# First projection: the transfers that swap blocks of queries and keys are issued by ACT instead of SP

## The chip, the cores and the metric

The kernel runs on one core of a Trainium2 chip. Its engines are TensorE (PE, matmuls), VectorE (DVE), the scalar engine (ACT), GpSimd (POOL) and the sync engine (SP), which only issues DMA transfers here. ACT and POOL can issue transfers too. Each engine runs its own program in order and waits for the others at semaphores. The metric is the device time of one execution in microseconds (us).

## The reference

The reference is one block of a diffusion transformer over 1024 latent tokens with 256 context tokens and a width of 1024. Its first step normalises and modulates all tokens and multiplies them by one large matrix `w_in`; what comes out is cut into inputs for a state-space mixer, for windowed attention (queries, keys, values) and for gates. The queries and keys of the latent tokens are turned by an angle that depends on the position:

```python
def apply_rope(x, cos, sin):
    x1, x2, x3, x4 = jnp.split(x, 4, axis=-1)
    rot = jnp.concatenate([-x2, x1, -x4, x3], -1)
    return x * cos + rot * sin
...
    z, xbc, dtr, q, k, v, g = split_projection(h @ w_in)
    q = apply_rope(q.reshape(b, L, ATTN_Q_HEADS, ATTN_HEAD_DIM), cos, sin)
    k = apply_rope(k.reshape(b, L, ATTN_KV_HEADS, ATTN_HEAD_DIM), cos, sin)
```

A head has 64 channels, so each quarter has 16. After it come the scan, attention, the two output projections, a residual step and 16 expert networks, all in float32.

## The kernel before

**Where the change sits.** The stages run one after another. The change is in the first projection, `project_f_stage`, about 81 to 748 us of the span. It makes the feature-major part of `h @ w_in` in blocks of 128 features, numbered f: 24 blocks for the convolution (0 to 23), 10 for queries and keys (24 to 33, called cycles n = 0 to 9 here; 8 of queries, 2 of keys), and 16 for the gates (34 to 49). One block is one *product* on TensorE.

**A product.** Matmuls at full float32 precision are made of three passes at a reduced format: weights and tokens are each split into a high part (a rounded copy) and a low part (the rest), and hi x hi, hi x lo and lo x hi are summed. A product is 48 matmuls of 512 columns (8 slices of the width, 3 passes, 2 halves of the latent tokens). The two key blocks have the context tokens too, 24 more of 256 columns. For each block the weights go this way: SP loads them to `w_raw` (L418, L433), ACT casts them to `w_hi` (L529), VectorE subtracts to get `w_lo` (L610), then TensorE may start. All of these have two buffers, taken in turn.

**A cycle of queries and keys.** With the block on partitions, a head's quarters are runs of 16 partitions, and turning needs each pair of neighbouring runs exchanged. No compute engine moves data across partitions here, so transfers do it. In cycle n:

- ACT copies the product of block 24 + n from PSUM to `f_out` (`evacuate`, L561; for keys also L560). This waits for the product and for `qk_lo` of cycle n - 2, which frees the buffer.
- Eight transfers of 16 partitions each copy `f_out` to `t_out` with neighbouring runs exchanged (`swap_halves`, L411 and L412, 64 KB each). They wait for the copy, and for the rotation of cycle n - 2.
- ACT casts the turned block of cycle n - 1 to `qk_hi` (`keep_hi`, L575), then casts the weights of block 24 + n + 2 (`split_hi`, L529).
- VectorE makes the `w_lo` of block 24 + n + 2 (`split_lo`, L610), then turns block 24 + n once its swap has landed (`rotate_in`, L629, L630, L633; here called the rotation), then makes `qk_lo` of cycle n - 1 (`keep_lo`, L650).
- POOL issues the stores of `qk_hi` and `qk_lo` (L713).

The copy of cycle n + 1 waits for the `qk_lo` at the end of cycle n, so the cycle closes in itself.

**What sets the order.** Each engine's program is written out by hand in this order. On SP, `swap_halves(n)` stands right ahead of the weight load of block 24 + n + 4, which waits for the `w_lo` of block 24 + n + 2 (it frees the buffer). The gates follow: ACT takes a sigmoid of each product (L569) and SP stores it (L423), while VectorE and POOL also compute part of the modulation (L671, L727).

Of the kernel before, what the change touches and what calls it, by code (L numbers as in the profile page):

```python
# [23 lines left out]
P = 128  # L24
# [3 lines left out]
CTX = 256  # L28
TOK = CTX + SEQ
# [100 lines left out]
def own(stack, nc, name, shape, dtype=F32):  # L130
    return stack.enter_context(nc.sbuf_tensor(name, shape, dtype))
# [190 lines left out]
def project_f_stage(s, cond_cols, mod, hi, lo, first, ahead, xbcF, xbcT, qkH, qkL, gF):  # L322
# [3 lines left out]
    NX, NQK, NG = CONV_CH // P, (QH + KVH) * HD // P, 2 * D // P  # L326
# [3 lines left out]
    with ExitStack() as st:  # L330
# [8 lines left out]
        wide = own(st, nc, "f_out", [P, 2, TOK])  # L339
        zeros = own(st, nc, "f_zeros", [P, BLANK])  # L340
        turned = own(st, nc, "t_out", [P, 2, TOK])
# [14 lines left out]
        used, acc_free = s.sem("f_w_used"), s.sem("f_acc_free")  # L356
# [8 lines left out]
        rot_step, swapped_in = s.sem("f_rot_step"), [s.sem(f"f_swapped_in{b}") for b in range(2)]  # L365
# [3 lines left out]
        turned_out = [s.sem(f"f_turned_out{b}") for b in range(2)]  # L369
# [10 lines left out]
        NT = NXS + GROUPS  # L380
# [8 lines left out]
        with nc.Block() as block:  # L389

            @block.sync
            def _(sp):
                sp.dma_start(squares[:], s.squares.rearrange("p (a q) -> p a q", q=P)[:, 0:1, :]).then_inc(tables_in, 16)
                sp.dma_start(taps[:], s.x["taps"]).then_inc(taps_in, 16)
                sp.dma_start(cos[:], s.cosine).then_inc(turns_in, 16)
                sp.dma_start(sin[:], s.sine).then_inc(turns_in, 16)
                sp.dma_start(cond[:], cond_cols).then_inc(cond_in, 16)
                with sp.Fori(1, NX // 2) as i:
                    for b in range(2):
                        sp.wait_ge(w_free, 2 * i + (b + 1))  # L400
                        sp.dma_start(w[:, b], wv[:, :, ds(2 * P * i + (XBC0 + P * b), P)]).then_inc(w_in[b], 16)

                def swap_halves(n):
                    b = n % 2
                    sp.wait_ge(acc_free, NX + n + 3)
                    if n < 2:
                        sp.wait_ge(turned_out[b], 8 * NT + 16)
                    else:
                        sp.wait_ge(rot_step, 2 * n - 2)
                    for a in range(0, P, 32):  # L410
                        sp.dma_start(turned[a:a + 16, b, CTX:TOK], wide[a + 16:a + 32, b, CTX:TOK]).then_inc(swapped_in[b], 16)  # L411
                        sp.dma_start(turned[a + 16:a + 32, b, CTX:TOK], wide[a:a + 16, b, CTX:TOK]).then_inc(swapped_in[b], 16)  # L412

                for n in range(NQK):
                    if n >= 4:
                        swap_halves(n - 4)
                    sp.wait_ge(w_free, NX + n + 1)
                    sp.dma_start(w[:, n % 2], wv[:, :, Q0 + P * n:Q0 + P * n + P]).then_inc(w_in[n % 2], 16)  # L418

                def store_gate(n):  # L420
                    f, row = NX + NQK + n, n * P
                    sp.wait_ge(acc_free, f + 3)
                    sp.dma_start(gF[row:row + P, :], wide[:, n % 2, CTX:TOK]).then_inc(gate_out[n % 2], 16)  # L423

                def store_rest(c):
                    sp.wait_ge(ada_made, c + 1)
                    sp.dma_start(mod[:, (2 + c) * D:(3 + c) * D], ada_row).then_inc(ada_out, 16)

                for n in range(NG):
                    if n < 4:  # L430
                        swap_halves(NQK + n - 4)
                    sp.wait_ge(w_free, NX + NQK + n + 1)
                    sp.dma_start(w[:, n % 2], wv[:, :, G0 + P * n:G0 + P * n + P]).then_inc(w_in[n % 2], 16)  # L433
                    if n >= 3:
                        store_gate(n - 3)
                    if n - 4 in SUM_AFTER:
                        store_rest(SUM_AFTER[n - 4])
                ahead.load(s, sp)
                for n in range(NG - 3, NG):
                    store_gate(n)  # L440
                    if n == NG - 1:
                        for c in range(REST):
                            if c not in [SUM_AFTER[k] for k in SUM_AFTER if k + 4 < NG]:
                                store_rest(c)
# [75 lines left out]
            def _(act):  # L520
# [5 lines left out]
                def split_hi(f, b, turn):  # L526
                    act.wait_ge(w_in[b], 16 * turn + 16)
                    act.wait_ge(used, f + 1)
                    nc.scalar.copy(whi[:, b], w[:, b]).then_inc(hi_made, 1)  # L529

                def turned_copy(f, b, turn):
                    act.wait_ge(tp_full, f + 1)
                    act.wait_ge(turned_out[b], 16 * turn + 16)
                    nc.scalar.copy(turned[:, b, 0:CTX], cxt[:, b, CTX:2 * CTX]).then_inc(ctx_turned, 1)
                    nc.scalar.copy(turned[:, b, CTX:TOK], tp[:]).then_inc(tp_free, 1)

                def evacuate(f, b, kind, turn, within):
                    act.wait_ge(used, f + 3)
                    if kind == "xbc":
                        latents_only = isinstance(f, int) and f >= NT  # L540
                        act.wait_ge(conv_step, CS * f + CS)
                        if not latents_only:
                            nc.scalar.copy(padded[:, b, 2:2 + CTX], cxt[:, b, 0:CTX])
                        nc.scalar.copy(padded[:, b, 6 + CTX:6 + CTX + SEQ], lat[:, b, :]).then_inc(acc_free, 1)
                        if not isinstance(f, int) or 0 < f <= NT:
                            turned_copy(f - 1, 1 - b, turn - (1 - b))
                        if isinstance(f, int) and f >= NXS + 2:
                            act.wait_ge(wide_out[b], 16 * (turn - NXS // 2))
                        act.wait_ge(conv_step, CS * f + 3 * CS)
                        if not latents_only:  # L550
                            nc.scalar.activation(wide[:, b, 0:CTX], conv[:, b, 0:CTX], ACT.Silu, bias=tap[:, b, CONV_W:CS])
                        nc.scalar.activation(wide[:, b, CTX:TOK], conv[:, b, 4 + CTX:W_OUT], ACT.Silu,
                                             bias=tap[:, b, CONV_W:CS]).then_inc(wide_made, 1)
                    elif kind in ("q", "k"):
                        if within < 2:
                            act.wait_ge(wide_out[b], 16 * (NX - NXS) // 2)
                        else:
                            act.wait_ge(qk_lo_made, within - 1)
                        if kind == "k":
                            nc.scalar.copy(wide[:, b, 0:CTX], cxt[:, b, 0:CTX])  # L560
                        nc.scalar.copy(wide[:, b, CTX:TOK], lat[:, b, :]).then_inc(acc_free, 1)  # L561
                    else:
                        act.wait_ge(qk_lo_made, NQK - 1 + b)
                        if isinstance(turn, int):
                            if turn > (NX + NQK) // 2:
                                act.wait_ge(gate_out[b], 16 * (turn - (NX + NQK) // 2))
                        else:
                            act.wait_ge(gate_out[b], 16 * turn - 16 * ((NX + NQK) // 2))
                        nc.scalar.activation(wide[:, b, CTX:TOK], lat[:, b, :], ACT.Sigmoid).then_inc(acc_free, 1)  # L569

                def keep_hi(n):
                    b, a = n % 2, CTX if n < NQ else 0
                    act.wait_ge(rot_step, 2 * n + 2)
                    act.wait_ge(qk_out[b], 32 * (n // 2))
                    nc.scalar.copy(qhi[:, b, a:TOK], wide[:, b, a:TOK]).then_inc(qk_hi_made, 1)  # L575

                def step(f, b, kind, turn, within):
                    split_hi(f + 1, 1 - b, turn + b)
                    evacuate(f, b, kind, turn, within)
# [6 lines left out]
                    step(f, f % 2, "xbc", f // 2, f)  # L586
                split_hi(NX + 1, 1, NX // 2)
                evacuate(NX, 0, "q", NX // 2, 0)
                for n in range(1, NQK):
                    step(NX + n, n % 2, "q" if n < NQ else "k", (NX + n) // 2, n)  # L590
                    keep_hi(n - 1)
                step(NX + NQK, 0, "gate", (NX + NQK) // 2, 0)
                keep_hi(NQK - 1)
# [2439 lines left out]
```

## Time and profile before

| what | us |
|---|---|
| median of 3 runs | 2726.47 (2726.16 to 2729.87) |
| the profiled execution, its own time | 2728.03 |
| its span | 2726.4 |
| PE busy in the span | 2425.6 (89%) |
| DVE busy | 1710.5 (63%) |
| ACT busy | 1090.6 (40%) |

The span is the time from the first to the last instruction of the profiled execution. Busy time counts compute only; a transfer's issue is not in it, but it has its own rows with the time from the start to the end of the issue, under the name of the engine with a q (SPq, ACTq). Idle time in brackets behind a row stands ahead of that instruction, with what ended it. A row's name is what is written, an arrow, and what is read; `w_raw`, `w_hi`, `w_lo`, `f_out`, `t_out`, `qk_hi` and `qk_lo` are the tensors named above, `f_lat` is the product in PSUM.

### The profile page before, as it was taken

What the parts mean: (1) busy time and instruction counts of PE and PEld (TensorE: products, weight loads), DVE (VectorE), ACT (ScalarE), POOL (GpSimd) and SP (SyncE); (2) the same over time, 40 slices, a digit from 0 to 9 for tenths busy, and PEclk for the clock granted to TensorE, in tenths of its full rate; (3) what the DMA queues carried; (4) which work ended last, traced back from release to release, by engine and by line L of the source; (5) the groups of instructions that cost most, each with busy time, mean ns of one, the idle gap of its engine ahead of it and who ended that gap; (6) DMA issues with size and microseconds to landing.
All of it is one profiled execution on the core that took longest, in us unless ns stands there. A gap on an engine that the chain in (4) does not pass through costs nothing. (4 is left out here: it accounts for less than half of the span.)

```text
span 2726.4 us, 32819 instructions
## 1 busy us (share of the span) xinstructions
PE 2425.6 (89%) x12804; PEld 1983.2 (73%) x12804; DVE 1710.5 (63%) x1827; ACT 1090.6 (40%) x1363; POOL 484.0 (18%) x385
## 2 busy tenths in 40 slices
PE   7899999989989996894999969999872899999993
PEld 2788888777788885673666659999661788888882
DVE  5555555444234773783565557674666699999996
ACT  3333332221123111551333454442432577777772
POOL 0000000021003432894000000000343011111112
PEclk8899999999999998996999979999895899999996
DMA  5222234576336865976444269978435699999994
GB/s 217 76 77 79 77 125 108 154 233 224 120 114 211 293 250 175 319 264 171 64 75 99 64 186 263 265 212 226 156 116 224 254 381 404 401 400 397 396 382 139
DMA packets 360756, 572.02 MB, mean 210 GB/s; under 512 B 25014, under 2 KB 269206, under 8 KB 337258
## 3 DMA queue, kind: packets, MB, share of 16 engines
q1 hardware_dynamic: 331610, 464.93, 51.2%
q0 software_dynamic: 23376, 97.36, 11.1%
q10 hardware_dynamic: 5632, 7.87, 1.0%
q8 instruction: 90, 1.47, 0.2%
q14 instruction: 48, 0.39, 0.0%
HBM read 460.09 MB, written 104.49 MB: 207 GB/s over the span
## 5 line engine op out<-in xcount | busy, mean ns | idle before, releaser
L2653 DVE TENSOR_TENSOR e_wlo<-e_w,e_whi 128x2048 fp32r<-128x2048 f32 x188 | 425.4, 2289 | 42.4 <-ACT e_whi L2602 41.1
L2602 ACT CAST e_whi<-e_w 128x2048 fp32r<-128x2048 f32 x192 | 365.3, 1909 | 124.0 <-PE e_gu L2779 83.0
L459 PE MATMUL f_lat<-h_hi,w_hi 128*128 128x512 f32 x800 | 255.1, 400 | 20.5 <-DVE w_lo L610 20.5
L459 PE MATMUL f_lat<-h_lo,w_hi 128*128 128x512 f32 x800 | 252.0, 396 | 0.0
L459 PE MATMUL f_lat<-h_hi,w_lo 128*128 128x512 f32 x800 | 251.9, 396 | 0.0
L2113 PE MATMUL b_acc<-b_hi,b_whi 128*128 128x256 f32 x768 | 219.1, 285 | 7.2 <-issue 7.2
L2113 PE MATMUL b_acc<-b_hi,b_wlo 128*128 128x256 f32 x768 | 218.4, 284 | 0.0
L2113 PE MATMUL b_acc<-b_lo,b_whi 128*128 128x256 f32 x768 | 218.4, 284 | 0.0
L459 PEld LDWEIGHTS f_lat<-h_hi,w_hi 128*128 128x128 f32 x800 | 138.1, 189 | 52.3 <-DVE w_lo L610 20.9
L459 PEld LDWEIGHTS f_lat<-h_lo,w_hi 128*128 128x128 f32 x800 | 140.7, 189 | 30.1
L459 PEld LDWEIGHTS f_lat<-h_hi,w_lo 128*128 128x128 f32 x800 | 140.5, 189 | 30.0
L610 DVE TENSOR_TENSOR w_lo<-w_raw,w_hi 128x1024 fp32r<-128x1024 f32 x50 | 61.1, 1224 | 158.3 <-ACT w_hi L529 158.3
L1778 DVE CUSTOM_DVE_ANT_0 a_masked<-a_a_ps,a_mask 128x640 f32<-128x640 f32 x128 | 105.4, 824 | 81.3 <-PE a_a_ps L1669 77.5
L1696 PE MATMUL a_c_ps<-a_prob,a_v 128*128 128x512 f32 x304 | 155.5, 595 | 0.0
L2113 PEld LDWEIGHTS b_acc<-b_hi,b_whi 128*128 128x128 f32 x768 | 148.6, 194 | 7.6 <-issue 7.6
L1735 ACT ACTIVATE a_prob<-a_b_ps 128x512 f32<-128x512 f32 x152 | 89.4, 598 | 150.9 <-DVE a_b_ps L1796 82.2
L2113 PEld LDWEIGHTS b_acc<-b_lo,b_whi 128*128 128x128 f32 x768 | 148.6, 193 | 0.0
L2113 PEld LDWEIGHTS b_acc<-b_hi,b_wlo 128*128 128x128 f32 x768 | 148.5, 193 | 0.0
L624 DVE SCALAR_TENSOR_TENSOR conv_acc<-conv_in,conv_tap_cols,conv_acc 128x1284 f32<-128x1284 f32 (+1 forms) x96 | 145.0, 1511 | 3.4
L2779 PE MATMUL e_gu<-e_whi,e_xhi 128*128 128x512 f32 x512 | 140.3, 396 | 3.1 <-DVE e_xlo L2657 2.4
L2779 PE MATMUL e_gu<-e_wlo,e_xhi 128*128 128x512 f32 x512 | 138.5, 393 | 0.0
L2779 PE MATMUL e_gu<-e_whi,e_xlo 128*128 128x512 f32 x512 | 137.3, 390 | 0.0
(375 smaller groups left out, 5416.4 us busy)
## 6 DMA issues: line engine op xcount, KB each, us to landing
e_w<-in_w_gate_up SPq DMA_DIRECT2D x128, 1024.0 KB, 11.0
e_w<-in_w_down SPq DMA_DIRECT2D x64, 1024.0 KB, 9.1
w_raw<-in_w_in SPq DMA_DIRECT2D x50, 512.0 KB, 4.0
t_space<-xbcT POOLq DMA_DIRECT2D x18, 1280.0 KB, 6.3
before<-t_space SPq DMA_DIRECT2D x16, 1024.0 KB, 4.5
y_before<-before SPq DMA_DIRECT2D x64, 256.0 KB, 6.2
l_w<-in_w_ssd_br SPq DMA_DIRECT2D x20, 768.0 KB, 7.3
xbcT<-t_out POOLq DMA_DIRECT2D x20, 640.0 KB, 4.4
```

The source lines that it names most:

```text
L459: mm = nc.tensor.matmul(o, weights[:, b, k, :], part[:, k, a:a + n], start=(k == 0 and n_pass == 0), stop=(k == KT - 1 and n_pass == 2))
L610: nc.vector.tensor_tensor(wlo[:, b], w[:, b], whi[:, b].bitcast(F32), ALU.subtract).then_inc(w_free, 1)
L624: nc.vector.scalar_tensor_tensor(conv[:, b, a:W_OUT], padded[:, b, a + c:c + W_OUT], tap[:, b, c:c + 1], conv[:, b, a:W_OUT], ALU.mult, AL ...
L1696: nc.tensor.matmul(out, values(v, c, g), prob[:, T % PR], start=first, stop=last).then_inc(tiles_summed, 1)
L1735: nc.scalar.activation(prob[:, T % PR], b_ps[:, T % 2], ACT.Exp, scale=SCALE).then_inc(exps_made, 1)
L1778: V.tensor_tensor_reduce(masked[:, h % 2], a_ps[:, h % 2, A0:A0 + KEYS], mask[:, variant(m)], 1.0, NEG, ALU.add, ALU.max, top[:, h:h + 1]) ...
L2113: mm = nc.tensor.matmul(acc[:, b, int(k >= KY), 0:NW], weights[:, b, k, :], part[:, k, at:at + NW], start=(k in (0, KY) and n_pass == 0), ...
L2602: nc.scalar.copy(whi[:, slot % SPLIT], w[:, slot]).then_inc(w_hi, 1)
L2653: V.tensor_tensor(wlo[:, slot % SPLIT], w[:, slot], whi[:, slot % SPLIT].bitcast(F32), ALU.subtract).then_inc(w_split, 1)
L2779: mm = nc.tensor.matmul(gu[:, 512 * c:512 * c + 512], part[:, b, k, :], weights[:, slot % SPLIT, 512 * c:512 * c + 512], start=(k == 0 and ...
```

## The change

`swap_halves` moves from SP's program to ACT's, with its two waits and its eight transfers unchanged. ACT issues them right behind the copy of the same cycle, ahead of `keep_hi` and of the next `split_hi`. SP keeps the weight loads and, later, the gates' stores.

```diff
 # sync engine
-                def swap_halves(n):
-                    b = n % 2
-                    sp.wait_ge(acc_free, NX + n + 3)
-                    if n < 2:
-                        sp.wait_ge(turned_out[b], 8 * NT + 16)
-                    else:
-                        sp.wait_ge(rot_step, 2 * n - 2)
-                    for a in range(0, P, 32):
-                        sp.dma_start(turned[a:a + 16, b, CTX:TOK], wide[a + 16:a + 32, b, CTX:TOK]).then_inc(swapped_in[b], 16)
-                        sp.dma_start(turned[a + 16:a + 32, b, CTX:TOK], wide[a:a + 16, b, CTX:TOK]).then_inc(swapped_in[b], 16)
...
                 for n in range(NQK):
-                    if n >= 4:
-                        swap_halves(n - 4)
                     sp.wait_ge(w_free, NX + n + 1)
                     sp.dma_start(w[:, n % 2], wv[:, :, Q0 + P * n:Q0 + P * n + P]).then_inc(w_in[n % 2], 16)
...
                 for n in range(NG):
-                    if n < 4:
-                        swap_halves(NQK + n - 4)
                     sp.wait_ge(w_free, NX + NQK + n + 1)
...
 # scalar engine
+                def swap_halves(n):
+                    b = n % 2
+                    act.wait_ge(acc_free, NX + n + 3)
+                    if n < 2:
+                        act.wait_ge(turned_out[b], 8 * NT + 16)
+                    else:
+                        act.wait_ge(rot_step, 2 * n - 2)
+                    for a in range(0, P, 32):
+                        act.dma_start(turned[a:a + 16, b, CTX:TOK], wide[a + 16:a + 32, b, CTX:TOK]).then_inc(swapped_in[b], 16)
+                        act.dma_start(turned[a + 16:a + 32, b, CTX:TOK], wide[a:a + 16, b, CTX:TOK]).then_inc(swapped_in[b], 16)
...
                 evacuate(NX, 0, "q", NX // 2, 0)
+                swap_halves(0)
                 for n in range(1, NQK):
                     step(NX + n, n % 2, "q" if n < NQ else "k", (NX + n) // 2, n)
+                    swap_halves(n)
                     keep_hi(n - 1)
```

ACT's program before, from the copy of cycle 2 to the copy of cycle 3. L561 is the copy, L575 the cast to qk_hi, L529 the cast of weights:

```order
L561 COPY f_out<-f_lat 128x1024 [waits f_qk_lo_made,f_w_used]
L575 CAST qk_hi<-f_out 128x1024 [waits f_qk_out1,f_rot_step]
L529 CAST w_hi<-w_raw 128x1024 [waits f_w_used,f_w_in0]
L561 COPY f_out<-f_lat 128x1024 [waits f_qk_lo_made,f_w_used]
L575 CAST qk_hi<-f_out 128x1024 [waits f_qk_out0,f_rot_step]
```

The same place of ACT's program after the change, where L546 is the copy, L570 and L571 the swap, L560 the cast to qk_hi and L514 the cast of weights:

```order
L546 COPY f_out<-f_lat 128x1024 [waits f_qk_lo_made,f_w_used]
L570 DMA t_out<-f_out 16x1024 [waits f_rot_step,f_acc_free]
L571 DMA t_out<-f_out 16x1024
L570 DMA t_out<-f_out 16x1024
L571 DMA t_out<-f_out 16x1024
L570 DMA t_out<-f_out 16x1024
L571 DMA t_out<-f_out 16x1024
L570 DMA t_out<-f_out 16x1024
L571 DMA t_out<-f_out 16x1024
L560 CAST qk_hi<-f_out 128x1024 [waits f_qk_out1,f_rot_step]
L514 CAST w_hi<-w_raw 128x1024 [waits f_w_used,f_w_in0]
L546 COPY f_out<-f_lat 128x1024 [waits f_qk_lo_made,f_w_used]
```

Between the copy and the two casts stand the eight issues of the swap.

SP's program before, one cycle and the start of the next:

```order
L411 DMA t_out<-f_out 16x1024 [waits f_turned_out1,f_acc_free]
L412 DMA t_out<-f_out 16x1024
L411 DMA t_out<-f_out 16x1024
L412 DMA t_out<-f_out 16x1024
L411 DMA t_out<-f_out 16x1024
L412 DMA t_out<-f_out 16x1024
L411 DMA t_out<-f_out 16x1024
L412 DMA t_out<-f_out 16x1024
L418 DMA w_raw<-in_w_in 128x8x128 [waits f_w_free]
L411 DMA t_out<-f_out 16x1024 [waits f_rot_step,f_acc_free]
```

SP's program after, the ten weight loads of the queries and keys, those of the first four gates, and the first store of a gate:

```order
L405 DMA w_raw<-in_w_in 128x8x128 [waits f_w_free] x10
L418 DMA w_raw<-in_w_in 128x8x128 [waits f_w_free] x4
L410 DMA gF<-f_out 128x1024 [waits f_acc_free]
```

What is left on SP are weight loads, each with its wait for a free buffer.

## Rows read from the trace of the kernel before

**Rows 1.** Waits, 395 to 620 us: waiting instruction <- releaser, total, times, longest.

```profile
ACT f_out L561 <- DVE qk_lo L650: 62.5, 6, 10.6
...
DVE t_out L629 <- DMA t_out<-f_out: 45.0, 10, 5.6
...
PE f_lat L459 <- DVE w_lo L610: 11.1, 4, 5.4
```

**Rows 2.** Timeline of ACT, cycle 2: start, duration, instruction, [idle before it].

```profile
463.08 1.01 ACT L561 COPY f_out<-f_lat 128x1024 f32<-128x1024 f32 x1 [9.75 <-DVE qk_lo L650]
463.99 1.05 ACT L575 CAST qk_hi<-f_out 128x1024 fp32r<-128x1024 f32 x1
464.94 1.05 ACT L529 CAST w_hi<-w_raw 128x1024 fp32r<-128x1024 f32 x1
476.62 1.01 ACT L561 COPY f_out<-f_lat 128x1024 f32<-128x1024 f32 x1 [10.64 <-DVE qk_lo L650]
```

**Rows 3.** Timeline of SP, three of the eight swap issues of cycle 2.

```profile
464.12 0.51 SPq L411 DMA_DIRECT2D t_out<-f_out  x1
...
465.93 1.45 SPq L412 DMA_DIRECT2D t_out<-f_out  x1
...
469.33 0.58 SPq L412 DMA_DIRECT2D t_out<-f_out  x1
```

**Rows 4.** Timeline of VectorE, cycle 2.

```profile
466.02 1.23 DVE L610 TENSOR_TENSOR w_lo<-w_raw,w_hi 128x1024 fp32r<-128x1024 f32 x1 [3.03 <-ACT w_hi L529]
471.71 1.23 DVE L629 TENSOR_TENSOR t_out<-t_out,sin 128x1024 f32<-128x1024 f32 x1 [4.47 <-DMA t_out<-f_out]
472.86 1.22 DVE L630 TENSOR_TENSOR f_out<-f_out,cos 128x1024 f32<-128x1024 f32 x1
```

**Rows 5.** Line 2489, issues on SP and ACT: count, min/median/max ns, first and last start.

```profile
L2489 SPq DMA_DIRECT2D e_w<-moe x8: 320/432/436, 2684.2 to 2694.9; - x8
L2489 ACTq DMA_DIRECT2D e_w<-moe x8: 353/450/456, 2684.2 to 2694.9; - x8
```

**Rows 6.** Timeline of ACT, start of the scan stage.

```profile
1063.86 0.59 ACTq L1298 DMA_DIRECT2D y_all_cum<-cumrow  x2
1064.48 1.28 ACT L1306 ACT_TABLE_LOAD   x1 [14.85 <-issue]
```

**Rows 7.** Timelines of SP and VectorE, cycle 1.

```profile
451.47 0.51 SPq L411 DMA_DIRECT2D t_out<-f_out  x1
...
455.83 0.59 SPq L412 DMA_DIRECT2D t_out<-f_out  x1
...
458.16 1.22 DVE L629 TENSOR_TENSOR t_out<-t_out,sin 128x1024 f32<-128x1024 f32 x1 [3.58 <-DMA t_out<-f_out]
```

**Rows 8.** Timelines of ACT, SP and VectorE, cycle 9.

```profile
558.18 0.37 ACT L560 COPY f_out<-f_ctx 128x256 f32<-128x256 f32 x1 [10.56 <-DVE qk_lo L650]
...
559.35 1.27 ACT L575 CAST qk_hi<-f_out 128x1280 fp32r<-128x1280 f32 x1
...
559.49 0.51 SPq L411 DMA_DIRECT2D t_out<-f_out  x1
...
566.07 0.59 SPq L412 DMA_DIRECT2D t_out<-f_out  x1
...
568.40 1.23 DVE L629 TENSOR_TENSOR t_out<-t_out,sin 128x1024 f32<-128x1024 f32 x1 [5.58 <-DMA t_out<-f_out]
```

**Rows 9.** Timelines of TensorE (products 35, 36 begin) and ACT (sigmoids of 36, 37).

```profile
562.88 0.73 PE L459 MATMUL f_lat<-h_hi,w_hi 128*128 128x512 f32 x2 [2.45 <-DVE w_lo L610]
...
579.76 1.22 PE L459 MATMUL f_lat<-h_hi,w_hi 128*128 128x512 f32 x2 [5.41 <-DVE w_lo L610]
...
594.08 1.03 ACT L569 ACTIVATE f_out<-f_lat 128x1024 f32<-128x1024 f32 x1 [13.47 <-PE f_lat L459]
...
605.20 1.02 ACT L569 ACTIVATE f_out<-f_lat 128x1024 f32<-128x1024 f32 x1 [9.16 <-PE f_lat L459]
```

**Rows 10.** Busy time by stretch: span, PE, PEld, DVE, ACT, POOL, PEclk, DMA share, GB/s.

```profile
582.00:586.00 4.00, 4.00 (x11) 3.09 (x10) 0.00 (x0) 0.00 (x0) 0.00 (x0) 0.52 0.91 290
```

## Prediction

> **What bounds the kernel now.** I read the waits of the stretch first, then one cycle of it engine by engine, because the waits only say who was late and the cycle says why. In the first projection TensorE is the engine that must not stop; after it, every later stage starts only once this one is over, so what TensorE loses here the whole kernel loses. In the stretch of the queries and keys it stood still 11.1 us in 4 pieces, all on VectorE's w_lo subtraction [rows 1]. The same view shows the loop behind it: the scalar engine's copy of the next block waits for VectorE's qk_lo (62.5 us in 6 waits), VectorE waits for the swapping transfers (45.0 us in 10). Nothing there waits for the transfer of a weight.
>
> One cycle, that of n = 2, closes like this. The copy starts at 463.08 and the next one at 476.62 [rows 2], a period of 13.54 us. It is a chain of four parts. From the copy to the first swap issue at 464.12 it is 1.04. The eight issues run to 469.33 + 0.58 = 469.91, which is B = 5.79 us [rows 3]. From there to the rotation at 471.71 it is 1.80, the landing of the last transfer [rows 4]. From the rotation to the next copy it is 4.91 (four VectorE operations and the hand-over). 1.04 + 5.79 + 1.80 + 4.91 = 13.54. A product without context needs 11.2 us or less (two sigmoids that each waited for TensorE start 11.12 apart [rows 9]), so DVE, ACT and SP together set the pace, not TensorE. What hides beside SP's eight issues today are ACT's two casts, 463.99 and 464.94, and VectorE's subtraction at 466.02: they are over 4 us before the rotation can begin.
>
> **The change, part by part.**
> *The weight transfers alone on SP.* They are no longer behind the eight issues, as the order of SP shows above. That buys nothing: the load issued in cycle n is cast in cycle n + 2, more than a whole period later, and in the view of the waits no cast waits for a transfer. Worth 0; the cover is over 10 us of slack. In the new order SP's wait is for the subtraction, which comes later; that slack still holds.
>
> *Eight issues on ACT, between its copy and its two casts.* This puts the issues in front of three steps that lay beside them. ACT has to get through the issues, then qk_hi's cast (0.95 from its start to that of the next cast), then w_hi's cast (1.08 to the start of the subtraction), and VectorE has the subtraction w_lo in its program ahead of the rotation (1.15 from one such operation to the next, 471.71 to 472.86) [rows 2, 4]. So the rotation comes 0.95 + 1.08 + 1.15 = 3.18 us after the last issue, where it came 1.80 after it; the landing is inside these 3.18. That is +1.38 a cycle if ACT issues as fast as SP.
>
> *What an issue costs on ACT.* No swap is issued there in this trace. The nearest rows are one line that both engines run on equal 256 KB pieces: median 432 ns on SP, 450 on ACT [rows 5], so 0.018 more, 0.14 a cycle. From below, ACT's shortest on that line is 0.353; from above, take the swaps' 0.59 stretched to 0.75, since the long ones (1.45 for one in cycle 2 [rows 3]) show that an issue can be held up. I take SP's durations plus 0.14, as it is the same transfer and the same neighbours: the stores of qkH and qkL that POOL issues come at the same point of the cycle as before.
>
> That an instruction of ACT stays behind its issues is in the trace: at the start of the scan stage an issue runs 1063.86 + 0.59 = 1064.45 and the table load, which needs no data, starts at 1064.48 [rows 6].
>
> *The sum.* Cycle 1: its issues ran from 451.47 to 455.83 + 0.59 = 456.42 (B = 4.95), and the rotation came 1.74 later, at 458.16, so 3.18 - 1.74 + 0.14 = +1.58 [rows 7]. Cycles 2 to 8 (seven alike): 3.18 - 1.80 + 0.14 = 1.52 each, +10.64. Cycle 9: issues 559.49 to 566.66 (7.17), rotation at 568.40, 1.74 later, and the cast is wider by 0.22 (1.27 against 1.05) [rows 8]: 3.40 - 1.74 + 0.14 = +1.80. Cycle 0 costs about 0.5 on VectorE, which the wait for TensorE's product in cycle 1 takes in. Together +14.0: the new period is 15.06 us.
>
> *The end of the loop.* Product 36 started at 579.76 after 5.41 us idle; its w_lo now comes 14.0 later, at 593.8. Today it starts at half clock: its first pair took 1.22 us where the pair after a gap of 2.45 took 0.73 [rows 9], the granted clock from 582 to 586 is 0.52 (1.2 of 2.4 GHz) [rows 10], and the product was over at 594.08, 14.3 after its start: 3.1 more than 11.2. Now product 35 has the long gap: product 34 begins a period earlier (15.1, 0.3 for the context part of the copy, and 1.6 for cycle 9's longer issues and cast: 17.0), and runs 11.2, which leaves 5.8 idle, no less than the 5.41 after which the clock was down. Its w_lo is ready at 558.2 (copy of cycle 9) + 12.2 (cycles 1 to 8) + 1.3 (the copy) + 7.17 + 0.14 + 1.17 + 1.08 + 1.23 = 582.5; at half clock it ends at 582.5 + 14.3 = 596.8, and product 36 follows at once at full clock, over at 608.0 where it was 594.08: +13.9. Behind that the gates are bound by TensorE and all moves along. Were product 35 at full clock, it would be +10.9 (593.8 + 11.2 = 605.0).
>
> The gaps in the middle (15.06 - 11.2 = 3.9 us) may or may not lower the clock; between gaps of 2.45 and 5.41 this trace shows no row. A half-clock product of 14.3 still fits in 15.06, so it costs nothing either way.
>
> **A rule beside it.** The eight issues are on the path of every cycle, 5.79 of 13.54 us, whichever engine runs them [rows 2, 3]. The Trainium skill (DMA: Bandwidth & Descriptors, Issuing engines are not separate DMA queues) says that spreading transfers over issuing engines saves only the sequencer's own issue time. By that rule alone the change is worth 0, since nothing waits for the weight issue that SP now makes sooner; the +13.9 is what the same time costs on ACT. It speaks against rival 2.
>
> **The rivals.**
> 1. *ACT's casts are not held back.* If casts could run while the issues go on, the cycle would stay at 13.54 and the time at 2726.5. For it: an engine that has work queued goes on with it. Against it: the table load at 1064.48 [rows 6], and the casts stand behind the issues in the program. The Trainium skill (Advanced Engine Details and Errata, Sequencer Loop) says that other engine instructions can be read and queued while a control instruction runs; taken so, this rival is what it gives, and by the table load's row it doesn't happen. Chance 0.06.
> 2. *Issues on ACT are cheap, so the kernel gets faster.* A cycle breaks even at B = 4.41 (5.79 - 1.38), 0.55 us an issue. At ACT's shortest, 0.353 and 0.04 between two [rows 5], B is 3.1 and a cycle is 1.3 shorter; nine make 11.8, which takes all of the 11.1 us of stalls and the 3.1 of half clock: 2726.5 - 14 = 2712.5. For it: those rows. Against it: the swaps took 0.59 on SP again and again, longer than bigger transfers. Chance 0.05.
> 3. *The long issue vanishes* on a queue without weight loads: 0.85 a cycle less in cycles 2 to 8 and 2.1 in cycle 9, +13.9 - 6.0 - 2.1 = +5.8: 2732.3. For it: cycle 1 had none, B = 4.95 [rows 7]. Against it: cycle 1 also had no stores of qk_hi and qk_lo from POOL beside it, and these stay. Chance 0.10.
> 4. *ACT issues more slowly*, 0.75 each: 8 x 0.14 = 1.1 more a cycle, +10: 2750. Chance 0.07.
>
> **How the numbers follow.** The forecast has 0.72. The profiled execution took 2728.03 (span 2726.4), 1.56 above the median of 2726.47: 2741.9 for it, 2740.4 for the median. Its own spread, 10.9 to 13.9 by the clock and up to 4 more for issues of 0.65, is 2736 to 2745. The range takes in rival 3 and reaches 2732 to 2746; outside are rivals 1, 2 and 4. A measurement of this kernel can tell 0.2% (5.5 us) from no change: faster is rival 2, 0.05; within it are rival 1 and the lower edge of rival 3, 0.08; slower 0.87.
>
> **What would show it.** In the profile after: the copies of cycles 2 to 7 about 15.1 us apart (13.5 if rival 1 holds, 12.2 if rival 2, 14.2 if 3, over 16 if 4); eight ACT issues of 0.6 between copy and qk_hi's cast; the rotation no longer waiting for a transfer but directly behind w_lo; TensorE's waits for w_lo 22 to 26 us in 8 or more pieces (fewer us if the middle products run at half clock); the slow pairs after the gap before product 35 and not before 36; and the gates' sigmoids 14 us later. The forecast is wrong if the rotation still waits for the swap.

## The result, and the profile after

The changed kernel takes 2739.31 us (median of 6 runs, 2738.38 to 2742.78) and the kernel before 2726.31 (6 runs, 2724.34 to 2729.87): a ratio of 1.0049 with a 95% interval of 1.0036 to 1.0062, so 13.0 us slower by the medians. The forecast was 2740.4. The profiled execution took 2738.38 (span 2736.7), that of before 2728.03.

The cycles of ACT after the change, with the first and the last of the eight issues of cycle 2 (timeline: start, duration, engine, instruction, idle before it). Line 546 is the copy, 570 and 571 are the swap, 560 casts to qk_hi and 514 casts the weights:

```profile
465.23 1.02 ACT L546 COPY f_out<-f_lat 128x1024 f32<-128x1024 f32 x1 [6.08 <-DVE qk_lo L648]
472.24 1.05 ACT L560 CAST qk_hi<-f_out 128x1024 fp32r<-128x1024 f32 x1 [5.99 <-issue]
473.19 1.04 ACT L514 CAST w_hi<-w_raw 128x1024 fp32r<-128x1024 f32 x1
480.31 1.01 ACT L546 COPY f_out<-f_lat 128x1024 f32<-128x1024 f32 x1 [6.08 <-DVE qk_lo L648]
...
466.27 0.52 ACTq L570 DMA_DIRECT2D t_out<-f_out  x1
...
468.10 1.48 ACTq L571 DMA_DIRECT2D t_out<-f_out  x1
...
471.53 0.61 ACTq L571 DMA_DIRECT2D t_out<-f_out  x1
```

VectorE in the same cycle:

```profile
474.26 1.22 DVE L608 TENSOR_TENSOR w_lo<-w_raw,w_hi 128x1024 fp32r<-128x1024 f32 x1 [9.12 <-ACT w_hi L514]
475.40 1.22 DVE L627 TENSOR_TENSOR t_out<-t_out,sin 128x1024 f32<-128x1024 f32 x1
```

These answer to [rows 2], [rows 3] and [rows 4]. The issues run from 466.27 to 472.14, 5.87 us, where they took 5.79 on SP. The cast that stood at 0.91 after the copy now waits 5.99 for "issue", and the rotation at 475.40 has no idle time of its own ahead of it: it starts 1.14 after the w_lo subtraction, and that one waited 9.12 us for ACT. From one copy to the next it is 480.31 - 465.23 = 15.08, where it was 13.54.

The waits of the stretch after the change (waiting instruction <- releaser: total, times, longest):

```profile
DVE w_lo L608 <- ACT w_hi L514: 107.3, 17, 9.5
ACT qk_hi L560 <- issue: 53.1, 9, 6.3
...
ACT f_out L546 <- DVE qk_lo L648: 36.5, 6, 6.1
...
PE f_lat L444 <- DVE w_lo L608: 19.8, 8, 4.0
```

Against [rows 1], the 45.0 us that VectorE waited for the transfers are gone, and its waits for ACT's weight casts are 107.3. TensorE waits 19.8 us in 8 pieces, not 11.1 in 4; the forecast said 22 to 26 in 8 or more, fewer if middle products ran at half clock, which some did.

TensorE where products 28, 29, 31 and 35 begin, and ACT's sigmoids of products 35 and 36:

```profile
475.62 0.73 PE L444 MATMUL f_lat<-h_hi,w_hi 128*128 128x512 f32 x2 [2.24 <-DVE w_lo L608]
490.62 1.02 PE L444 MATMUL f_lat<-h_hi,w_hi 128*128 128x512 f32 x2 [3.54 <-DVE w_lo L608]
...
520.69 0.73 PE L444 MATMUL f_lat<-h_hi,w_hi 128*128 128x512 f32 x2 [3.57 <-DVE w_lo L608]
...
581.88 0.73 PE L444 MATMUL f_lat<-h_hi,w_hi 128*128 128x512 f32 x2 [4.05 <-DVE w_lo L608]
...
594.93 1.03 ACT L554 ACTIVATE f_out<-f_lat 128x1024 f32<-128x1024 f32 x1 [3.61 <-PE f_lat L444]
...
606.21 1.03 ACT L554 ACTIVATE f_out<-f_lat 128x1024 f32<-128x1024 f32 x1 [9.32 <-PE f_lat L444]
```

Stretches after the change (columns as in rows 10):

```profile
492.00:496.00 4.00, 4.00 (x15) 3.17 (x14) 3.13 (x3) 0.68 (x1) 0.47 (x1) 0.71 0.42 125
...
520.00:524.00 4.00, 3.31 (x10) 2.60 (x11) 3.90 (x4) 0.00 (x0) 0.00 (x0) 0.70 0.50 130
...
583.00:587.00 4.00, 4.00 (x12) 3.11 (x11) 3.72 (x3) 0.10 (x1) 0.00 (x0) 0.57 0.49 133
```

The granted clock fell to half in the products behind the gaps of 3.54, 3.57 and 4.05 us (the stretches above hold both levels, so their means lie between 0.5 and 1) and stayed up after the one of 2.24 and the shorter ones. In the middle that cost nothing, as the product was done before the next copy could use it. Product 35 took 13.05 from its start to its sigmoid, 1.85 more than 11.2. Product 36 follows it without a gap.

The sigmoid of product 36 comes 12.1 us later than before (594.08 [rows 9]), of which 0.6 was there before the first swap: the copy of cycle 0 starts at 439.81 here and at 439.23 before. The rest, 11.6 us, is made in the loop. The next stage's first load starts 12.1 later as well (769.3 for 757.2), the scan stage 11.9 (1065.2 for 1053.3), and the span ends 10.3 later. Single executions of one kernel lie further apart than these figures do (2724.34 to 2729.87 before), and the medians say 13.0.

### The profile page after: what moved, and what is told of

The parts are those of the page before. It is cut to its first block and busy times, and to the rows that moved or that the text cites. A ratio compares the mean times of both kernels' runs of the same rounds, so it can differ in the third digit from the quotient of the medians.

```text
span 2736.7 us, 32819 instructions
## 1 busy us (share of the span) xinstructions
PE 2433.8 (89%) x12804; PEld 1988.8 (73%) x12804; DVE 1709.6 (62%) x1827; ACT 1090.9 (40%) x1363; POOL 483.8 (18%) x385
```

## The experiments

Each kernel is timed against the kernel before on the same chip. "Period" is a quarter of the time from the copy of cycle 3 to that of cycle 7. "Loop" is the time from the copy of cycle 0 to the sigmoid of product 36, less the 154.85 us of the kernel before. Both are read from one profiled execution of each kernel. e4, e6, e10 and e12 are edits of the kernel before, the others of the changed one. Line numbers differ from kernel to kernel; the names say what a row is.

| kernel | ratio (95% interval) | median, before beside it | period | loop |
|---|---|---|---|---|
| before | 1 | | 13.45 | 0 |
| changed | 1.0049 (1.0036 to 1.0062) | 2739.31, 2726.31 | 15.04 | +11.6 |
| e1 casts first | 1.0092 (1.0078 to 1.0106) | 2752.83, 2728.73 | 16.44 | +23.1 |
| e2 between the casts | 1.0006 (0.9997 to 1.0015) | 2729.64, 2728.73 | 14.08 | +2.6 |
| e8 casts first, weights held | 1.0005 (0.9996 to 1.0014) | 2729.39, 2727.73 | 13.47 | +0.4 |
| e3 w_lo last | 1.0080 (1.0066 to 1.0094) | 2748.56, 2728.73 | 15.44 | +19.5 |
| e11 w_lo last, weights held for the wrong swap | 1.0072 (1.0058 to 1.0086) | 2748.23, 2727.53 | 15.33 | +18.7 |
| e13 w_lo last, weights held for the next swap | 1.0007 (0.9998 to 1.0016) | 2732.65, 2730.31 | 13.51 | +5.3 |
| e7 changed, stores late | 1.0023 (1.0014 to 1.0032) | 2734.25, 2727.53 | 14.22 | +4.8 |
| e6 before, stores late | 0.9987 (0.9978 to 0.9996) | 2723.70, 2727.73 | 12.73 | -6.4 |
| e9 casts first, weights and stores late | 1.0001 (0.9992 to 1.0010) | 2727.15, 2727.73 | 13.74 | -1.9 |
| e4 four issues each | 0.9979 (0.9969 to 0.9988) | 2722.64, 2728.73 | 13.32 | -7.0 |
| e12 four each, weights held | 0.9977 (0.9968 to 0.9987) | 2721.46, 2727.53 | 12.94 | -8.6 |
| e10 four each, weights and stores late | 0.9955 (0.9941 to 0.9969) | 2713.32, 2727.73 | 11.30 | -14.9 |

The theory was that the eight issues cost by what they hold back on ACT. The first rival was that ACT is the worse issuer (A), the second that weights alone on SP do something by themselves (B).

### Is it the place on ACT, or ACT? (e1, e8)

```diff
                 evacuate(NX, 0, "q", NX // 2, 0)
+                split_hi(NX + 2, 0, NX // 2 + 1)
                 swap_halves(0)
                 for n in range(1, NQK):
-                    step(NX + n, n % 2, "q" if n < NQ else "k", (NX + n) // 2, n)
+                    evacuate(NX + n, n % 2, "q" if n < NQ else "k", (NX + n) // 2, n)
+                    keep_hi(n - 1)
+                    split_hi(NX + n + 2, n % 2, (NX + n + 2) // 2)
                     swap_halves(n)
-                    keep_hi(n - 1)
-                step(NX + NQK, 0, "gate", (NX + NQK) // 2, 0)
+                evacuate(NX + NQK, 0, "gate", (NX + NQK) // 2, 0)
```

`step` is a weight cast (`split_hi`) followed by a copy (`evacuate`); the edit takes it apart.

> The changed kernel with one thing put elsewhere: ACT's program has the two casts of a cycle (qk_hi, then w_hi) ahead of the eight swap issues, not behind them. All transfers still go out from ACT, the weights are alone on SP. Theory (the cost is what the issues hold back on ACT): the rotation waits for the landing again, the period of a cycle is 13.54 + 8 x 0.02 = 13.7 us, and the time is about 2727.5. Rival A (the cost is ACT as the issuing engine: slower issues, slower landing): the period stays at 15.0 to 15.1 and the time at 2739. Rival B (weights alone on SP bring something that the casts' delay hid): below 2724.

It was 1.0092, worse than the change and outside every expectation. ACT and SP of that run in cycle 3, and VectorE's rotation:

```profile
484.95 1.01 ACT L546 COPY f_out<-f_lat 128x1024 f32<-128x1024 f32 x1 [12.90 <-DVE qk_lo L650]
485.86 1.05 ACT L560 CAST qk_hi<-f_out 128x1024 fp32r<-128x1024 f32 x1
485.99 0.51 ACTq L570 DMA_DIRECT2D t_out<-f_out  x1
...
486.80 1.05 ACT L514 CAST w_hi<-w_raw 128x1024 fp32r<-128x1024 f32 x1
...
491.23 0.61 ACTq L571 DMA_DIRECT2D t_out<-f_out  x1
...
489.13 0.37 SPq L405 DMA_DIRECT2D w_raw<-in_w_in  x1
...
496.68 1.23 DVE L629 TENSOR_TENSOR t_out<-t_out,sin 128x1024 f32<-128x1024 f32 x1 [7.57 <-DMA t_out<-f_out]
```

The first half of the theory holds: with the casts ahead, they run beside the issues (486.80 lies between 485.99 and 491.84), and VectorE waits for the transfer again. But the rotation comes 4.84 us after the last issue, not 1.80. In between SP had sent its weight load at 489.13, in the middle of the eight issues: w_lo was ready early, and SP, with nothing else in its program, sent the load at once. That is a third theory (C): the 512 KB of a weight load run beside the swap and delay its landing. Run e8 takes only that away:

```diff
+                def swap_landed(n):
+                    sp.wait_ge(swapped_in[n % 2], 128 * (n // 2) + 128)
+
                 for n in range(NQK):
+                    if n >= 4:
+                        swap_landed(n - 4)
                     sp.wait_ge(w_free, NX + n + 1)
```

(and the same ahead of the loads of the first four gates).

> The kernel of run e1_casts_first (both casts ahead of the swap issues on ACT) with one wait more on SP: the weight load of a cycle goes out only when that cycle's swap has landed. Theory C (in that run the weight load, freed by the early w_lo, went out in the middle of the eight issues and delayed the last landing from 1.8 to 4.8 us after them): the landing is back at 1.8, the period at 13.7, the time at 2727 to 2728. Theory A (ACT as the issuing engine is what costs): it stays near 2752.

It was 1.0005 with a period of 13.47. Cycle 4 of that run (in cycle 3 the rotation also starts 1.76 after the last issue):

```profile
490.40 1.01 ACT L553 COPY f_out<-f_lat 128x1024 f32<-128x1024 f32 x1 [10.54 <-DVE qk_lo L657]
...
496.58 0.61 ACTq L578 DMA_DIRECT2D t_out<-f_out  x1
...
498.95 1.23 DVE L636 TENSOR_TENSOR t_out<-t_out,sin 128x1024 f32<-128x1024 f32 x1 [4.38 <-DMA t_out<-f_out]
```

The last issue ends at 497.19 and the rotation starts 1.76 later. So all eight transfers go out from ACT here, weights are alone on SP, and nothing is left of the cost. Rival A falls, and so does a gain from B. C is shown, as e1 and e8 differ in SP's wait alone: a weight load beside the swap costs 3 us a cycle (16.44 against 13.47). Through what the load delays the landing is not shown. Before the change SP's own order kept the two apart, since the load stood behind the eight issues.

### One cast held back instead of two (e2)

The swap stands behind `keep_hi(n - 1)` and ahead of the weight cast.

> The changed kernel with the eight swap issues on ACT between the cast to qk_hi and the cast of the weights. Theory: only the weight cast and the subtraction stand behind the issues, 1.08 + 1.15 = 2.23 us to the rotation where the landing takes 1.80: a period of 14.1 to 14.2, and 9 cycles make about 5 us more than before, 2731 to 2732. Rival A (ACT as the issuing engine): as the changed kernel, 2739. A linear share of the cost by the number of casts held back would give 2733.

The period is 14.08, just under the 14.1 to 14.2 expected. The loop is only 2.6 longer and the ratio 1.0006, under the 5 us foreseen. One reason is at the end of the loop: products 35 and 36 begin like this, the second one without a gap and so without a row here:

```profile
573.30 1.22 PE L444 MATMUL f_lat<-h_hi,w_hi 128*128 128x512 f32 x2 [2.90 <-DVE w_lo L608]
```

The long gap of 5.41 ahead of product 36 is replaced by shorter ones, so part of the added 0.6 us a cycle fell into time that TensorE lost before too. The other is that cycle 9's issues took 5.81 us here (565.04 to 570.85) where they took 7.17 before: the 1.99 us issue of [rows 8] is missing.

### The subtraction off the path (e3, e11, e13)

```diff
                 for n in range(1, NQK):
-                    split_lo(NX + n + 2, n % 2)
                     rotate_in(NX + n, n % 2, n)
                     keep_lo(n - 1)
+                    split_lo(NX + n + 2, n % 2)
```

> The changed kernel (issues ahead of both casts on ACT) with VectorE's program changed: the w_lo subtraction of a cycle stands behind qk_lo, not ahead of the rotation. Theory: the rotation waits for nothing on ACT then, so it starts at the landing, 1.8 us after the issues, and the period is 13.7 although the casts are as late as in the changed kernel. w_lo comes about 15 us after the copy, which TensorE feels at product 35 alone: 3 to 4 us over before, 2729 to 2731. Rival (the late weight cast itself starves TensorE): 2739 or more.

It was 1.0080. VectorE did wait for the transfer and no longer for ACT, but w_lo now ended within 0.1 us of the next copy's end (482.52, 482.48), and SP's weight load went out beside the next swap, with its first issue:

```profile
482.51 0.51 ACTq L570 DMA_DIRECT2D t_out<-f_out  x1
...
482.54 0.37 SPq L405 DMA_DIRECT2D w_raw<-in_w_in  x1
...
492.05 1.23 DVE L627 TENSOR_TENSOR t_out<-t_out,sin 128x1024 f32<-128x1024 f32 x1 [9.53 <-DMA t_out<-f_out]
```

The eight issues end at 489.04, 6.53 after they began, and the rotation follows 3.01 later: both are longer than in the changed kernel and in e8. Run e11 holds the load as e8 does:

> The kernel of run e3_lo_last (issues ahead of both casts on ACT as in the change, the w_lo subtraction behind qk_lo on VectorE) with SP's weight load held until the cycle's swap has landed. In e3_lo_last the w_lo of a cycle ended just as the next swap began, and the weight load went out beside it. If that collision was what made that run slow: the landing is back at about 1.8, the period near 13.7, and what stays is product 35's late w_lo: 2729 to 2732. If the late weight casts starve TensorE by themselves: 2740 or more.

It was 1.0072, nothing gained. The expectation was wrong in its wait: the swap of the same cycle has long landed when w_lo frees the buffer here, so SP was held by nothing and sent the load at 480.55, in the first of the eight issues (480.47). Run e13 waits for the swap of the next cycle:

> As e11_lo_last_weights_wait, with SP's wait put one cycle later. There the wait was for the swap that had already landed when w_lo freed the buffer, so the weight load still went out 1 us after the next copy, beside the next swap (landing 2.5 us after the issues, an issue of 1.7 to 2.2). Here SP holds the load until the swap of the next cycle has landed. If that load beside the swap is what made both runs slow: landing at 1.8, one long issue of 1.45 left from the stores, a period of 13.7, and product 35's late w_lo as the one cost: 2728 to 2732. If the late casts and the late w_lo starve TensorE by themselves: 2740 or more.

It was 1.0007 with a period of 13.51. The last issue ends at 485.99 and the rotation follows 1.81 later:

```profile
485.38 0.61 ACTq L578 DMA_DIRECT2D t_out<-f_out  x1
...
487.80 1.23 DVE L634 TENSOR_TENSOR t_out<-t_out,sin 128x1024 f32<-128x1024 f32 x1 [7.56 <-DMA t_out<-f_out]
```

In this kernel the issues still stand ahead of both casts on ACT, and the cost is nearly gone. That shows the whole path of the change: issues, casts, and then the subtraction that VectorE has ahead of its rotation. Take the subtraction away from there and late casts do no harm, so long as the weight load does not meet a swap. Of the 5.3 us in the loop, 2.2 have come by the copy of cycle 9, 1.3 of them in cycle 7: the copy that ends it waits 6.12 us for TensorE, which could start product 32 only at 534.34, behind its late w_lo. The other 3.0 come behind that copy, with the late w_lo of product 35.

### The time of the issues themselves (e7, e6, e9)

POOL's stores of qk_hi and qk_lo are held until the swap of the cycle after the next has landed:

```diff
                     pool.wait_ge(qk_lo_made, n + 1)
+                    if n + 2 < NQK:
+                        pool.wait_ge(swapped_in[b], 128 * (n // 2 + 1) + 128)
```

> The changed kernel with nothing but POOL's stores of qk_hi and qk_lo held until the swap of the cycle after the next has landed. The issues stand ahead of the casts, so their time is on the path whole: with the one long issue of a cycle gone (1.45 to 0.61, as in e6_stores_late_sp and e9_and_stores_late), the period falls from 15.05 to about 14.2, eight cycles give 6 to 7 us: 2732 to 2734. If in the changed kernel something beside the issues sets the rotation: no change, 2739 to 2740.

This is the changed kernel with only the stores moved. The fourth issue of a cycle takes 0.62 instead of 1.48:

```profile
480.67 1.01 ACT L546 COPY f_out<-f_lat 128x1024 f32<-128x1024 f32 x1 [6.08 <-DVE qk_lo L648]
...
483.54 0.62 ACTq L571 DMA_DIRECT2D t_out<-f_out  x1
...
494.89 1.02 ACT L546 COPY f_out<-f_lat 128x1024 f32<-128x1024 f32 x1 [6.08 <-DVE qk_lo L648]
```

The period is 14.22, 0.82 less, and the ratio 1.0023. Shortening the issues shortens the cycle by as much (in cycle 3 they take 5.00 us instead of 5.80), so they are on the path whole, and the long issue of these cycles comes from the stores beside it.

> The kernel before (swap on SP) with POOL's stores of qk_hi and qk_lo held until the swap of the cycle after the next has landed (cycles 0 to 7), so that they do not run beside the swap issues. If these stores make the one long issue of a cycle (1.45 instead of 0.59): the eight issues take 5.0, the period falls from 13.5 to 12.7, nine cycles give 8 to 9 us, and the gap before product 36 and its half clock shrink too: 2714 to 2718. If the long issue has another cause: period 13.5, 2726.

The same edit on the kernel before gives a period of 12.73, as expected, and 6.4 us in the loop, but a ratio of only 0.9987 (3.5 us). The forecast of 8 to 12 us was too high: a gap of 4.5 us ahead of product 36 remains, and some of the loop's gain is not seen in the whole time. What took that was not traced.

> Run e8_weights_after_swap and the late stores of run e6_stores_late_sp together: swap on ACT behind both casts, weights after the landing, stores after the landing. If the issuing engine is indifferent once order and neighbours are the same, this equals e6_stores_late_sp within 2 us (8 x 0.02 us more a cycle). If SP is the better issuer by itself: slower than that run by over 5 us.

1.0001: 3.5 us slower than e6 by the medians, between the two expectations. The trace names another cause than the issuer:

```profile
490.14 1.02 ACT L553 COPY f_out<-f_lat 128x1024 f32<-128x1024 f32 x1 [9.83 <-DVE qk_lo L657]
492.41 1.05 ACT L567 CAST qk_hi<-f_out 128x1024 fp32r<-128x1024 f32 x1 [1.25 <-DMA qkL<-qk_lo]
492.57 0.51 ACTq L577 DMA_DIRECT2D t_out<-f_out  x1
```

The cast to qk_hi waits for a late store that frees its buffer, and the swap stands behind the cast: the first issue comes 2.43 after the copy, not 1.04. With the swap on SP, e6 does not feel that wait. It is a cost of ACT's program order, not of slower issues: eight take 5.00 us here and 4.94 in e6.

### Both engines issue (e4, e12, e10)

Four of the eight issues on each engine, ACT's behind both casts.

> Four of the eight issues of a swap on SP and four on ACT behind both casts, at the same time. If an issue's 0.6 us is the issuing engine's own: B halves to about 2.6 us, a cycle needs 1.04 + 2.6 + 1.8 + 4.9 = 10.3, below TensorE's 11.2, so the 11.1 us of waits and the 3.1 of half clock go: about 2712. If the two engines share what makes an issue long (the issues of one wait for the other's): B stays 5 to 5.8 and the time is 2724 to 2727.

0.9979, between the two expectations. Both engines start together, and ACT's third and fourth issue together take 2.96 us:

```profile
475.94 1.41 ACTq L584 DMA_DIRECT2D t_out<-f_out  x2
...
477.38 2.96 ACTq L584 DMA_DIRECT2D t_out<-f_out  x2
...
475.94 3.72 SPq L411 DMA_DIRECT2D t_out<-f_out  x4
479.70 0.81 SPq L417 DMA_DIRECT2D w_raw<-in_w_in  x1
```

The issues end at 480.34, 4.40 after they began (5.8 with one engine), and the rotation comes 2.85 later. So the period falls only from 13.45 to 13.32; of the loop's 7.0 us, 2.6 come in cycles 0 to 2 and 3.3 behind the copy of cycle 9, where the issue of 1.99 us is missing.

> Run e10_four_each_alone (2713.3) without the late stores: four issues on SP, four on ACT behind both casts, weights after the landing, stores as before. It tells which neighbour kept e4_four_each (2722.6) from that time. If the weight load was the one: a period of 11.2 to 11.6 and 2713 to 2716. If the stores were: a period of 12.4 to 13.2 and 2719 to 2723.

> Four issues on SP and four on ACT behind both casts (as e4_four_each, period 13.2 to 13.4), with weights and stores held until the swap has landed. If the neighbours' transfers made the landing late (2.8 us in e4_four_each): issues 2.6 to 3, landing 1.8, a period of 11.2, bound by TensorE; the 11.1 us of waits and the half clock go: 2712 to 2714. If the eight transfers themselves are the limit: a period of 12.5 or more, 2718 or more.

Holding the weights alone gives 0.9977, a period of 12.94, which is what was expected if the stores are the neighbour that counts. Holding the stores too gives 0.9955, a period of 11.30: TensorE has no wait left in the stretch and is at full clock all through it.

```profile
450.00:550.00 100.00, 100.00 (x455) 81.87 (x454) 47.85 (x41) 27.45 (x29) 7.41 (x14) 1.00 0.56 160
550.00:620.00 70.00, 70.00 (x297) 54.93 (x297) 32.93 (x28) 14.20 (x14) 18.70 (x33) 1.00 0.80 267
```

So an issue of a swap is the engine's own time when nothing else moves, and it stretches when the stores run beside it. This kernel beats the one before and the changed one, 14.4 us under the one before by the medians (8 to 16 by the interval of the ratio), and takes the 11.1 us of waits and the half clock that the prediction put as the most that was to be had.

## Why the prediction was right, and where it was off

**What bounds.** The cycle is set by the copy, the issues, what follows them, and four VectorE operations. After the change cycles 2 to 6 closed in 15.01 to 15.08, with 15.06 forecast. Cycles 1 to 8 together are 12.4 us longer (copy of cycle 0 to copy of cycle 9: 131.61 for 119.22), with 12.2 forecast.

**Eight issues ahead of the casts.** 3.18 us from the last issue to the rotation were forecast; in cycle 2 it was 475.40 - 472.14 = 3.26. Runs e8 and e13 each take one link of that chain away and lose the cost; e7 shortens the issues and the period follows.

**Issues on ACT.** 0.61 where SP had 0.59, 5.87 us for eight in cycle 2 where 5.93 was forecast. The rival that issues on ACT are cheap is ruled out by these rows. The rival that the casts are not held back is ruled out by the 53.1 us of `<- issue`, and rival 4, issues of 0.75, by the same rows; rival 3 did not come, since the one long issue of a cycle stayed (1.48 in cycle 2). Where instructions stand ahead of the issues in the program, they run beside them: in e1 the cast at 486.80 ran while the issues went on. The Trainium skill (Advanced Engine Details and Errata, Sequencer Loop) says that an engine instruction is pushed into a queue, while a control instruction starts executing; e1's row agrees with that.

**Cycle 9.** This term of the sum was mis-sized: +1.80 was forecast on the old 7.17 us for its issues, and it came to +0.4. They ran from 572.47 to 578.27, 5.80 us, so w_lo of product 36 came 13.3 later (591.83 for 578.49), 12.8 without the 0.6 from ahead of the loop, and not 14.0. The 1.99 us issue of [rows 8], which the forecast carried over, was not there.

**Half clock.** The place was right, product 35 and not 36. The size was not: the gap was 4.05 and not 5.8, and the product lost 1.85 and not 3.1: its first pair of matmuls still ran at full clock (0.73), where slow pairs from its start were forecast. The shorter gap does not explain the smaller loss by itself. In e12 product 36 came after a gap of only 3.04 and lost the whole 3.1 (571.85 to 586.14, 14.29 us):

```profile
571.85 1.22 PE L463 MATMUL f_lat<-h_hi,w_hi 128*128 128x512 f32 x2 [3.04 <-DVE w_lo L628]
...
586.14 1.03 ACT L573 ACTIVATE f_out<-f_lat 128x1024 f32<-128x1024 f32 x1 [13.44 <-PE f_lat L463]
```

What sets the size of this loss stays open. The two misses, cycle 9 and the half clock, make 11.6 in the loop where 13.9 was forecast. The medians' 13.0 lies between, with an interval from 10 to 17. That 2739.31 lies 1.1 us from the forecast is therefore partly luck: the loop itself was 2.3 us off.

**The weights alone on SP.** "That buys nothing" held for this change, but the reason given was only half of it: it looked at who waits for the weights and not at what a load that is free to go runs into. In the changed kernel w_lo is late by the same chain that costs the time, and the load goes out just as the rotation starts (475.40), when the swap has landed:

```profile
475.51 0.37 SPq L405 DMA_DIRECT2D w_raw<-in_w_in  x1
```

So the late casts kept the collision of e1 away. The forecast did not reckon with it; that it did not happen here was luck.

**The rule beside it.** The rule that spreading issues saves only the issuer's time (the Trainium skill, DMA: Bandwidth & Descriptors, Issuing engines are not separate DMA queues) fits e8, where all eight issues are ACT's and the time is as before. That saving is real where issues are on the path: e6 and e10 both hold the stores, and e10, which also divides the issues between two engines and holds the weights, is 10.4 us faster (2713.32 for 2723.70).

## What to carry to other kernels

Before transfers are moved to a compute engine's queue, ask what stands behind them in that engine's program, and follow it to whoever waits for it: here eight issues of 0.6 us held two casts, and through them a subtraction and the rotation. Put such issues behind the work that others need, as instructions that stand ahead of them ran beside them here (e1, e8); but look at what those instructions wait for, as the issues wait with them (e9). And a queue's order can be a shield: when a transfer is taken out from ahead of another, look at when the other will now start and what it will run beside, and put a wait there if it meets a short transfer that is on the path.

## What the runs showed of the hardware that was not expected

- A 512 KB weight load beside eight 64 KB transfers between partitions delayed the last landing by 3 us (1.76 to 4.84 after the last issue, e8 and e1), although it was sent by the other engine.
- The one long issue in each of the cycles 2 to 6 (1.1 to 1.5 us for 0.6) goes when POOL's stores of 512 KB are kept away (e6, e7), on SP and on ACT alike.
- In four runs one issue of cycle 9 took 1.9 to 2.0 us (1.99 before, 1.88 in e6, 2.01 in e8, 1.89 in e1). In each, one packet of the instruction queue moved at about the start of that issue. After the change that packet fell between 584 and 586 us, when no swap was being issued, and cycle 9 had no such issue. In e9 it moved at 566.15, during the last issue of cycle 9 (565.75 to 566.36), which was not longer. No run tested this.
- The length of a gap alone does not tell whether TensorE's granted clock falls, nor what the product loses. It fell in the product behind gaps of 3.54, 3.57, 4.05 and 5.41 us, but also behind 2.90 in e2 (the first pair took 1.22), behind 2.52 in e13 (granted clock 0.50 from 578 to 580) and behind 2.39 in e9 (0.55 from 566 to 568). It stayed up behind 2.24 in the changed kernel, 2.45 before and 2.62 in e8.
